# Attention scores: the low keys as two 64-row matmuls in two tiles of the array, with the high queries copied up by a DMA

**Trace summary.** How to read it: one execution, slowest core, us unless ns; L and a number is a source line. 1 busy time by engine, 2 the same in 40 slices (tenths; PEclk the granted TensorE clock), 3 DMA queues, 4 the chain that set the end, 5 groups by cost and what they waited for, 6 DMA issues and landing times.

```text
span 3216.1 us, 43727 instructions
## 1 busy us (share of the span) xinstructions
PE 3090.9 (96%) x15912; PEld 2612.7 (81%) x15912; DVE 1797.6 (56%) x1868; ACT 1449.3 (45%) x1804; POOL 420.6 (13%) x375
## 2 busy tenths in 40 slices
PE   7998999989975999999999999999999999999996
PEld 7997998968864888888888888888888888888885
DVE  6545887865655544545555455554545545455477
ACT  3215887871122444444444444444444444444455
POOL 2544241311112000010000000000000100000000
PEclk9998999999987999999999999999999999999998
DMA  6331010112334565665656656566665656656576
GB/s 209 123 108 50 11 31 25 40 48 112 117 141 153 183 210 185 212 213 186 209 183 210 205 195 212 181 210 193 199 213 184 216 184 208 211 182 217 182 255 220
DMA packets 371530, 532.70 MB, mean 166 GB/s; under 512 B 36720, under 2 KB 311920, under 8 KB 371440
## 3 DMA queue, kind: packets, MB, share of 16 engines
q1 hardware_dynamic: 356560, 488.50, 45.9%
q0 software_dynamic: 10656, 38.80, 4.6%
q10 hardware_dynamic: 4224, 4.19, 0.4%
HBM read 470.62 MB, written 60.82 MB: 165 GB/s over the span
## 4 chain that ended last, share of the span: by engine, by line
PE 86%; issue 5%; POOLq 2%; DVE 2%; POOL 2%; DMA 2%; ACT 1%; DVEq 0%; SPq 0%; ACTq 0%
PE ps_gu L869 44%; PE ps_y L906 20%; PE ps_o L777 6%; PE ps_pv L713 4%; PE ps_t L702 4%; PE ps_s L667 2%; PE ps_s L668 2%; PE ps_x L883 2%; PE ps_m L722 1%; PE ps_l L794 1%; PE ps_x L848 1%; POOLq L1598 1%; POOLq L1606 1%; POOL qkv L1612 1%; DMA out_y<-ln_more 1%
## 5 line engine op out<-in xcount | busy, mean ns | idle before, releaser
L1454 DVE TENSOR_TENSOR w_l<-w_raw,w_h 128x2048 fp32r<-128x2048 f32 x380 | 871.1, 2292 | 786.2 <-ACT w_h L1133 786.2
L1133 ACT ACTIVATE w_h<-w_raw 128x2048 fp32r<-128x2048 f32 x384 | 734.2, 1912 | 595.6 <-PE ps_gu L869 383.5
L869 PE MATMUL ps_gu<-w_h,x_h 128*128 128x512 f32 x2048 | 808.9, 395 | 1.4 <-DVE x_l L1492 1.4
L869 PE MATMUL ps_gu<-w_h,x_l 128*128 128x512 f32 x2048 | 799.2, 390 | 0.0
L869 PE MATMUL ps_gu<-w_l,x_h 128*128 128x512 f32 x2048 | 798.0, 390 | 0.0
L869 PEld LDWEIGHTS ps_gu<-w_h,x_l 128*128 128x128 f32 x2048 | 384.8, 188 | 81.9
L869 PEld LDWEIGHTS ps_gu<-w_h,x_h 128*128 128x128 f32 x2048 | 385.1, 188 | 78.3 <-DVE x_l L1492 1.8
L869 PEld LDWEIGHTS ps_gu<-w_l,x_h 128*128 128x128 f32 x2048 | 385.4, 188 | 77.2
L906 PE MATMUL ps_y<-w_h,hh 128*128 128x512 f32 x1024 | 322.7, 396 | 0.0
L906 PE MATMUL ps_y<-w_l,hh 128*128 128x512 f32 x1024 | 316.4, 390 | 0.0
L906 PE MATMUL ps_y<-w_h,hl 128*128 128x512 f32 x1024 | 315.9, 390 | 0.0
(11 more groups left out here) (230 smaller groups left out, 3994.9 us busy)
## 6 DMA issues: line engine op xcount, KB each, us to landing
w_raw<-in_w_gate SPq DMA_DIRECT2D x256, 512.0 KB, 3.6
w_raw<-in_w_up SPq DMA_DIRECT2D x256, 512.0 KB, 4.6
w_raw<-in_w_down SPq DMA_DIRECT2D x128, 1024.0 KB, 4.9
xin<-in_x SPq DMA_DIRECT2D x16, 512.0 KB, 5.6
xln_d<-xln SPq DMA_DIRECT2D x16, 512.0 KB, 5.1
res<-xln_d SPq DMA_DIRECT2D x16, 512.0 KB, 3.3
h_d<-hid SPq DMA_DIRECT2D x16, 512.0 KB, 2.6
acc_d<-acc SPq DMA_DIRECT2D x16, 512.0 KB, 2.6
```

What stands on the lines that cost most here:

```text
L869: last = nc.tensor.matmul(out_gu, a[:, k, tok], w[:, kk, :], start=k == 0 and q == 0, stop=k == KD - 1 and q == 2)
L1133: nc.scalar.activation(w_h[:, c % RING, :], w_raw[:, c % RING, :], ACT.Copy).then_inc(w_hi, 1)
L1454: nc.vector.tensor_tensor(w_l[:, c % RING, :], w_raw[:, c % RING, :], w_h[:, c % RING, :].bitcast(f32), ALU.subtract).then_inc(w_lo, 1)
```

**Starting point.**

- median of 3 runs: 3217.22 us (3214.73 to 3218.13)
- profiled execution: 3217.87 us, span 3216.1 us
- PE busy: 3090.9 us (96%)
- DVE busy: 1797.6 us (56%)
- ACT busy: 1449.3 us (45%)
- scores matmuls on the chain that ended last: L667 2%, L668 2% of the span

**Computes.**

```python
def block_attention(q, k, v):
    ...
    def one_block(qblk):
        s = jnp.einsum('bqhgd,bkhd->bhgqk', qblk, k).astype(jnp.float32) * scale
        p = jax.nn.softmax(s, axis=-1)
        return jnp.einsum('bhgqk,bkhd->bqhgd', p.astype(v.dtype), v)
...
def trunk(x, ...):
    x = layer_norm(x, ln_in_g, ln_in_b)
    for l in range(DEPTH):
        mix = token_mixer(x, ...)                       # norms, rotary, attention, pooling mixer, w_out
        x = layer_norm(ALPHA * x + mix, ln1_g[l], ln1_b[l])
        ff = expert_choice_ffn(x, ...)                  # 16 experts, each takes 128 tokens of a group
        x = layer_norm(ALPHA * x + ff, ln2_g[l], ln2_b[l])
    return x
```

**Modification.** The two matmuls of a step with the high keys stay as they are. The two with the low keys take only the high queries: the first reads partitions 0 to 63 (`qt_hl`), the second partitions 64 to 127 of a new tile `qt_up`, into which a DMA on the sync queue copies the high queries. The product of low queries and low keys is no longer formed. The sync queue issues these copies between its loads, each behind the turn that wrote the queries, and the key load of the next slot stands behind the copy of the second head. TensorE's and the sync engine's loops over the slots are written out; the others keep theirs.

```diff
+        qt_up = sb("qt_up", [P, 2, SEQ], f32r)
...
-            def stage_b(s, first, last_s):
-
-                if not last_s:
+            def copy_up(s, h):
+                for r in range(2):
+                    if h:
+                        sp.wait_ge(m_free, turn_no(s, s == SLOTS - 1, ("Q", h, r)) + 1)
+                    elif s:
+                        sp.wait_ge(m_free, turn_no(s - 1, False, ("Q", 0, r)) + 1)
+                    else:
+                        sp.wait_ge(m_free, r + 1)
+                    sp.dma_start(qt_up[HD:P, h % 2, r * 512:(r + 1) * 512].bitcast(f32),
+                                 qt_hl[0:HD, h % 2, r * 512:(r + 1) * 512].bitcast(f32)).then_inc(q_up[r], 16)
+
+            copy_up(0, 0)
+            for s in range(SLOTS):
+                copy_up(s, 1)
+                if s + 1 < SLOTS:
                     load_k(s + 1, False)
                     load_v(s + 1, False)
                     load_q(s + 1, False)
-
-            steps(sp, SLOTS, stage_b)
+                copy_up(s, 2)
+                copy_up(s, 3)
+                if s + 1 < SLOTS:
+                    copy_up(s + 1, 0)
...
             def scores(s, t, kt_at, early, q_number):
 
                 h = t // GT
-                keys = [bass.ds(at(pe, kt_at + c * 512), 512) for c in range(SEQ // 512)]
+                keys = [slice(kt_at + c * 512, kt_at + (c + 1) * 512) for c in range(SEQ // 512)]
+                tok = slice((t % GT) * P, (t % GT + 1) * P)
...
-                q = qt_hl[:, h % 2, (t % GT) * P:(t % GT + 1) * P]
                 for c in range(SEQ // 512):
-                    cols = slice(c * 512, (c + 1) * 512)
-                    nc.tensor.matmul(ps_s[t % 2][:, cols], q, kt_h[:, keys[c]], start=True, stop=False)
-                    last = nc.tensor.matmul(ps_s[t % 2][:, cols], q, kt_l[:, keys[c]], start=False, stop=True)
+                    nc.tensor.matmul(ps_s[t % 2][:, c * 512:(c + 1) * 512], qt_hl[:, h % 2, tok], kt_h[:, keys[c]],
+                                     start=True, stop=False)
+                if t % (GT // 2) == 0:
+                    pe.wait_ge(q_up[(t % GT) // (GT // 2)], 16 * (QH * s + h + 1))
+                for c, q in enumerate((qt_hl, qt_up)):
+                    rows = slice(c * HD, (c + 1) * HD)
+                    last = nc.tensor.matmul(ps_s[t % 2][:, c * 512:(c + 1) * 512], q[rows, h % 2, tok], kt_l[rows, keys[c]],
+                                            start=False, stop=True)
                 last.then_inc(s_done, 1)
...
             def stage_b(s, first, last_s):
-                here = at(pe, (s % 2) * SEQ)
-                there = at(pe, ((s + 1) % 2) * SEQ)
+                here, there = (s % 2) * SEQ, ((s + 1) % 2) * SEQ
...
-            steps(pe, SLOTS, stage_b)
+            for s in range(SLOTS):
+                stage_b(s, s == 0, s == SLOTS - 1)
```

More of the change, by code:

```diff
@@ L312, in encoder_layer @@
         q_split = sem("q_split")
+        q_up = [sem(f"q_up{r}") for r in range(2)]
         s_done, max_ready, exp_ready, t_done = sem("s_done"), sem("max_ready"), sem("exp_ready"), sem("t_done")
```

**Forecast.** TensorE was taken to set the pace in attention. Overlap less switches -16, late key load +6, first copy +2 and written-out loop -3 gave -11 us, so 3206 us, range 3188 to 3236.

**Effect.** Run time went up by 0.74%.

The changed kernel takes 3240.32 us (median of 6 runs, 3237.01 to 3243.7) against 3216.76 us for the kernel before (median of 6, 3214.73 to 3218.49). The ratio is 1.0074, 95% interval 1.0065 to 1.0084: slower by 23.6 us, and outside the predicted range of 3188 to 3236 us. The profiled execution is the fastest of the six, 3237.01 us; its span of 3234.9 us is 18.8 us longer than the span before, so the profile shows some 19 of the 23.6 us.

A forecast was written before the change was run, and what follows sets the result against it.

The forecast's parts named there:

- the price of a change of height: Attention steps on TensorE: each of two switches between full and half height costs about 0.05 us.
- the term -16 us: Attention scores matmuls: overlapping low-key halves, less two switches, save 0.12 to 0.13 us a step, 16 us in all.
- The strongest way to the other side: Attention steps: each switch waits for an empty array, about 0.17 us; +14 us, 3236 us; chance of slower overall 0.30.
- The late key load: Sync queue, before the key transposes: keys load behind the second head's copy, some 2 us stall in three slots, +6 us.
- The first copy: Start of attention: the first scores wait for the first copy of the high queries, +2 us.
- The written-out loop: TensorE's loop over slots: without it the 3.40 us back-edge gap and slow matmuls behind it go, counted -3 us.

The follow-up runs named there:

- the one with both taken out: Changed kernel with low-key matmuls back at full height and the key load ahead of the second query head's copy: 3215.2 us, ratio 0.9988 to the kernel before.

**Why the prediction was wrong.**

**The main cause.** The two half-height matmuls of a step overlap completely, but each step goes from full height to half height and back, and the two changes together cost more than was gained. With the pair on the same rows, so that it can't overlap, two steps without a stall took 7.12 us against 6.67 with overlap: 0.22 us a step won. With the same work at full height two steps took 6.40 us: the two changes cost 0.36 us a step. The net is +0.14 us in such a step, and 0.10 us in the mean of all steps. With the key load put back ahead of the copy, so that no keys come late, half height against full height was 3228.56 against 3215.20 us, 13.4 us lost where the prediction had 16 us won. The second cause, nearly as large, is the late load of the keys, 11.8 us.

**The step that failed** is the price of a change of height, and with it the term -16 us. The prediction took it as 0.05 us, what the first scores matmul of a step costs over the next. That extra is seen between matmuls of equal height, whose weight loads still run ahead. A change measured 0.18 us with two a step (0.17 as the mean of all steps, 42.8 us for 256 changes) and 0.19 us with four a step (49.5 us for 256 more). The trace shows its parts: the matmul of the new height starts 0.32 or 0.33 us after the one ahead instead of 0.23, when that one is about through, and its weights are loaded only from that moment, at 521.35 for the pair and at 521.78 for the transposes behind it. The strongest way to the other side that the prediction named was: each change waits until the array is empty, 0.17 us each, +14 us in place of -16. Its size is what came, +13.4 us. Its mechanism came in part: the wait was about 0.1 us, and the rest was the weight load that did not run ahead. The prediction gave this way less weight, and its 3236 us still fell 4 us short, mainly because the late key load was sized too small.

**The late key load: right mechanism, too small.** The sync queue loads the keys of the next slot only behind the copy of the second query head. The prediction counted 2 us of stall from this in each of three slots, +6 us. TensorE waited 7.6 us in three stalls, the steps with them were 9.1 us longer, and in whole runs the late load cost 10.4 us at full height (3225.64 against 3215.20) and 11.8 us at half height (3240.32 against 3228.56). Part of what was missing is the size of the wait: 2.35 us by the prediction's own figures was rounded to 2, and the third stall measured 2.96. The other part is the clock. The granted clock fell to 0.50, the lower of its two levels (1.2 GHz), behind the 2.96 us of idle time, and the matmuls ran slowly until about 533; the two steps around this stall were 4.3 us longer. In the execution at full height, with the late load kept, a wait of 2.39 us was followed by a fall to 0.50, and two steps were 4.2 us longer, while in the changed kernel a wait of 2.31 us was not followed by one and cost 2.4 us. That the wider spread of the changed kernel (3237.01 to 3243.7 us, against 3227.97 to 3231.34 without stalls) comes from this is likely: the mean granted clock was 0.981 and 0.982 in its two fastest executions and 0.979 in its two slowest. Which stalls the falls of those executions followed was not profiled, so it is not shown.

**The first copy** was put at +2 us; it cost nothing seen. Between the first scores matmul of the stage and the fourth step's (the profile merges the first three) lie 8.04 us after and 8.10 us before. The full-height matmuls come first in the step and hide the copy, which lands in 2.2 us; in a kernel with the wait ahead of them TensorE was idle for 1.5 us.

**The written-out loop** was put at -3 us, and the kernel with full height and the key load first, which keeps the copies and the written-out loop, came out 3.0 us faster than before (3215.2 against 3218.24 us). The size agrees as the sum of two parts, and the prediction had only the first of them, so the agreement is in part luck. The two steps around TensorE's jump back, with their gap of 3.40 us and the slow matmuls, became 5.2 us shorter, and 2.4 us came back in the other steps of the second and third slot. The first and the last slot, which have the copies but were written out in both kernels, took the same time to 0.1 us, so the copies are not what gave the 2.4 us back.

**The sum.** In whole runs: -3.0 us for the loop and the copies, +13.4 us for the changes of height, and +11.8 us for the late load at half height, together +22.1 us of the 23.6 us measured. The remaining 1.5 us comes from the baselines: the kernel before took 3216.76 us beside the changed kernel and 3218.24 us beside the one with both taken out.

**What to carry to other kernels.**

Two half-height matmuls on different rows do run at the price of one, but count the changes of height around them, at about 0.18 us each here, against the 0.22 us that a pair of 512 columns wins. One pair among full-height matmuls lost here, by 0.14 us in a quiet step; two pairs in a row between the same two changes should be slightly ahead (0.44 against 0.36 us), an estimate from these numbers that was not run. When a new transfer is put into a queue that works in order, look at what it waits for, what stands behind it and when that is needed: a copy of 128 KB that costs nothing by itself had to wait for the queries that it copies, and held a key load back behind that wait, from 405.13 to 520.66 us in one slot, enough to cost over 10 us in three slots. Price an idle gap of TensorE with the slow matmuls that may follow it, not with the gap alone.

**What was not expected of the hardware.**

A change of height cost about the same in both directions, and about half of it was the weight load: with four changes a step, starts were 0.43 us apart with both neighbours of another height, whichever came first, and 0.32 us where the weights of the matmul ahead had been loaded early. And the loop body was slightly faster than the same steps written out. In the second and third slot, which were the body of the loop, steps that transpose queries or keys and add halves of the output, but hold no product with the values, took 2.54 or 2.62 us before and 2.61 or 2.68 us written out, with the clock at full. In the first slot, which stood outside the loop in both kernels, such a step took 2.61 us in both. The cause was not looked for.
